# The x phase of a hybrid decoder block: V beside K in each run of keys, six banks, wider sums of squares

**Profile.** How to read it: one execution, slowest core, us unless ns; L and a number is a source line. 1 busy time by engine, 2 the same in 40 slices (tenths; PEclk the granted TensorE clock), 3 DMA queues, 4 the chain that set the end, 5 groups by cost and what they waited for, 6 DMA issues and landing times.

```text
span 678.1 us, 10813 instructions; the slowest of 8 cores (629.7 to 678.1 us)
## 1 busy us (share of the span) xinstructions
PE 636.4 (94%) x4546; PEld 589.1 (87%) x4546; DVE 300.5 (44%) x456; ACT 199.9 (29%) x310; POOL 224.6 (33%) x199
## 2 busy tenths in 40 slices
PE   1788899999999999999999999999999999999992
PEld 0555789988899988899988899999999999999991
DVE  2899652231432231432232342266776547554532
ACT  4753340011220011220011220066454546434320
POOL 2777851030530030530030510012056990033420
PEclk9999999999999999999999999999999999999996
DMA  7721300012010012020002010195544555556502
GB/s 196 230 94 47 94 32 1 7 57 63 1 63 1 15 49 62 1 63 1 26 38 64 5 59 1 31 321 177 181 161 145 175 177 177 177 177 211 190 5 67
DMA packets 22901, 61.71 MB, mean 91 GB/s; under 512 B 2226, under 2 KB 7346, under 8 KB 22834
## 3 DMA queue, kind: packets, MB, share of 16 engines
q1 hardware_dynamic: 22258, 60.31, 28.3%
q10 hardware_dynamic: 576, 0.52, 0.2%
HBM read 59.78 MB, written 1.05 MB: 90 GB/s over the span
## 4 chain that ended last, share of the span: by engine, by line
PE 82%; POOL 7%; DVE 6%; issue 3%; ACT 1%; DMA 0%; ACTq 0%; POOLq 0%; DVEq 0%
PE bank L1113 16%; PE bank L1115 15%; PE bank L1114 15%; PE bank L1103 8%; PE bank L1102 8%; PE bank L1104 8%; PE bank L1179 4%; PE bank L1154 4%; DVE core_x_lo_r L881 3%; PE bank L1162 2%; POOL core_yb L762 2%; POOL core_m L798 1%; POOL core_yb L804 1%; POOL core_yb_r L860 1%; POOL core_u L851 1%
## 5 line engine op out<-in xcount | busy, mean ns | idle before, releaser
L1113 PE MATMUL bank<-core_x_hi_r,core_w_hi_r 128*128 128x256 f32 (+1 forms) x704 | 230.4, 327 | 25.5 <-DVE core_x_lo_r L881 22.1
L1115 PE MATMUL bank<-core_x_hi_r,core_raw_r 128*128 128x256 f32 (+1 forms) x704 | 221.6, 315 | 0.0
L1114 PE MATMUL bank<-core_x_lo_r,core_w_hi_r 128*128 128x256 f32 (+1 forms) x704 | 221.3, 314 | 0.0
L1113 PEld LDWEIGHTS bank<-core_x_hi_r,core_w_hi_r 128*128 128x128 f32 x704 | 136.0, 193 | 39.7 <-issue 17.5
L1114 PEld LDWEIGHTS bank<-core_x_lo_r,core_w_hi_r 128*128 128x128 f32 x704 | 136.1, 193 | 9.1 <-issue 2.4
L1115 PEld LDWEIGHTS bank<-core_x_hi_r,core_raw_r 128*128 128x128 f32 x704 | 135.8, 193 | 8.2
L1102 PE MATMUL bank<-core_w_hi_r,core_x_hi_r 128*128 128x256 f32 x448 | 133.6, 298 | 0.0
L1104 PE MATMUL bank<-core_w_hi_r,core_x_lo_r 128*128 128x256 f32 x448 | 126.7, 283 | 0.0
L1103 PE MATMUL bank<-core_raw_r,core_x_hi_r 128*128 128x256 f32 x448 | 126.7, 283 | 0.0
L679 ACT ACTIVATE core_a<-bank 128x512 f32<-128x512 f32 (+2 forms) x40 | 19.7, 492 | 292.2 <-PE bank L1154 292.2
L892 DVE TENSOR_TENSOR core_raw_r<-core_raw,core_w_hi_r 128x1024 fp32r<-128x1024 f32 x64 | 84.5, 1321 | 14.7 <-ACT core_w_hi_r L657 14.7
(11 more groups left out here) (117 smaller groups left out, 826.0 us busy)
## 6 DMA issues: line engine op xcount, KB each, us to landing
core_raw<-w_all SPq DMA_DIRECT2D x81, 512.0 KB, 3.8
first_raw<-w_all SPq DMA_DIRECT2D x15, 512.0 KB, 3.8
core_x_raw<-xT SPq DMA_DIRECT2D x8, 512.0 KB, 5.6
first_x_raw<-xT SPq DMA_DIRECT2D x4, 512.0 KB, 10.5
core_o<-xT SPq DMA_DIRECT2D x8, 128.0 KB, 3.6
first_x_raw<-xT SPq DMA_DIRECT2D x2, 256.0 KB, 2.8
core_x_raw<-xT SPq DMA_DIRECT2D x2, 256.0 KB, 2.6
core_w_s<-w_s SPq DMA_DIRECT2D x1, 512.0 KB, 7.5
```

What stands on the lines that cost most here:

```text
L1113: pe.matmul(place, w_hi, hi, start=start, stop=False)
L1114: pe.matmul(place, w_hi, lo, start=False, stop=False)
L1115: ins = pe.matmul(place, w_lo, hi, start=False, stop=stop)
```

**Starting point.**

| what | value |
|---|---|
| time, median of 3 | 681.61 us (679.68 to 682.27) |
| profiled execution, its own time | 679.88 us |
| its span, core 2 | 678.1 us |
| next slowest cores | core 4: 661.2 us; core 3: 659.0 us; core 0: 658.8 us |
| PE busy (core 2) | 636.4 us, 94% of the span |
| VectorE (DVE), ScalarE (ACT), GpSimd (POOL) busy | 300.5, 199.9, 224.6 us |
| PE share of the chain that ended last | 82% |
| PE busy in 10:20, 20:30, 30:40, 40:50, 50:60 us | 4.87, 5.73, 8.55, 8.70, 7.61 us of 10 |
| VectorE busy in the same stretches | 6.42, 7.45, 10.00, 8.64, 9.19 us |
| VectorE scan of 512 logit columns (L997), mean | 1083 ns |

**Reference program.**

```python
# x (1, 2048, 1024) fp32; 8 heads of 128; chunks of 128 positions
h = rms_norm(x, norm_in)
u_a, v_a, z_a, q_b, k_b, v_b, z_b, gate_a, gate_b = split(h @ w_in)
y_a = gelu(u_a) * (tril(w_s) @ rms_norm(gelu(v_a), norm_v) + b_s) * silu(z_a)   # per chunk
y_b[t] = sum_(s<t) sigmoid(z_ts) * prod_(s<j<t)(1 - sigmoid(z_tj)) * v[s]       # z = q.k/sqrt(128)
merged = sigmoid(gate_a) * (y_a @ w_o_gmlp) + sigmoid(gate_b) * (y_b * silu(z_b)) @ w_o_sb
out = rms_norm(x + merged @ w_out, norm_final)
```

**Patch.**

- For the cores that hold two heads at a time, the x phase now computes, run by run, K of heads 0 and 1 by turns (each takes a quarter of its sum as the x chunk is ready), then V of both for each tile of the run. Q of heads 0 and 1 follows, then K of head 2. For a core that holds one head, K and V of head 0 take turns instead.
- In this phase the jobs use six PSUM banks by turns (the three of before, the two of logits and the one of the sum over keys).
- The first square of a run is written straight to the sum, 1024 columns wide; GpSimd adds three blocks of 1024 columns and then the two halves of 512, where it did seven adds of 512.
- x_hi and x_lo lie side by side by tile. Chunks of x waiting to be split lie in fewer buffers of their own and in the place where the last run's x will be.
- The first two weights are loaded with the first two chunks of x, in turns, from an input of their own; the splits of four weights belong to the x phase and are done by VectorE. The diagonal of the inverse root is an event of its own, after the next run's first chunk.

```diff
 PARTS = 4
 PROJ_BANKS, Z_BANKS, T_BANKS = 3, 2, 2
+X_BANKS = PROJ_BANKS + Z_BANKS + 1
 MOST_SLOTS, MOST_RAWS = 8, 7
-MOST_X_SLOTS = 7
+MOST_X_SLOTS = 9
 CHUNK_K = 2
...
+            self.x_weights = 2 * self.held
...
-        at = {}
+        at = {("vv", 0, a): -10.0 for a in range(self.keys)}
...
+    def x_phase(self):
+
+        ev = self.events
+        sources = [K, K + 1, V, V + 1] if self.pair else [K, V]
+        w = [self.weight(source, True) for source in sources]
+        ev += [("x", 0), ("split", 0), ("x", 1), ("split", 1), ("x", 2), ("x", 3)]
+        for t, run in enumerate(self.runs):
+            last = t + 1 == len(self.runs)
+            x = [[("x", (t + 1) * PARTS + i)] * (not last) for i in range(PARTS)]
+            jobs = [self.job("k", 0, w[0], run), self.job("k", 1, w[1], run) if self.pair else self.job("v", 0, w[1], run)]
+            order = [(p, j) for p in range(PARTS) for j in jobs]
+            if t == 0:
+                order[1], order[2] = order[2], order[1]
+            mm = [("mm", j, p) for p, j in order]
+            scaled = [("spread_rstd", t)] + [("evac", j) for j in jobs]
+            splits = [("split", self.x_weights + i) for i in range(2 if self.split_own else 1)] * last
+            if self.pair:
+                tiles = [self.job("vv", 0, w[-1], (tile, tile + 1)) for tile in range(*run)]
+                v = [self.parts(j)[:PARTS] for j in tiles]
+                read = [[("evac", j)] for j in tiles]
+                ev += mm + [("split", w[2]), ("split", w[3])] * (t == 0) + [("ss", t)]
+                ev += v[0] + x[0] + [("root", t)] + splits + v[1] + x[1] + scaled + read[0] + read[1]
+                for i in range(2, len(tiles)):
+                    ev += v[i] + x[i] + read[i]
+                for i in range(len(tiles), PARTS):
+                    ev += x[i]
+            else:
+                half = len(mm) // 2
+                if t == 0:
+                    ev += mm
+                else:
+                    ev += mm[:half] + before + mm[half:] + [("vturn", 0, t - 1)]
+                ev += [("ss", t)] + x[0] + [("root", t)] + splits + x[1] + x[2] + x[3]
+                before = scaled
+        return [] if self.pair else before
+
     def build_events(self):
         ev = self.events
         def own(kind, source, i):
             return self.parts(self.job(kind, i, self.weight(source + i, self.split_own)))
         main, eight, turn = [], range(KT), None
 
-        first = [self.weight(K + h, True) for h in range(self.held)]
-        ev += [("x", 0, 0), ("x", 0, 1)]
-        scaled = []
-        for t, run in enumerate(self.runs):
-            jobs = [self.job("k", h, w, run) for h, w in enumerate(first)]
-            after = [("x", t + 1, half) for half in range(2) if t + 1 < len(self.runs)]
-            after.insert(0 if self.pair else 1, ("ss", t))
-            ev += self.parts(jobs[0])[:PARTS] + scaled + after
-            for j in jobs[1:]:
-                ev += self.parts(j)[:PARTS]
-            scaled = [("spread_rstd", t)] + [("evac", j) for j in jobs]
+        scaled = self.x_phase()
+        if not self.pair:
+            turn = ("vturn", 0, len(self.runs) - 1)
         for h in range(HEADS):
             if h >= self.held:
                 w = self.weight(K + h, True)
                 events = [e for run in self.runs for e in self.parts(self.job("k", h, w, run))]
                 main += events[:2] + [turn] * (turn is not None) + events[2:]
             main += own("q", Q, h)
+            if h < self.held:
+                continue
...
-        lead = (PROJ_BANKS - self.held) * job
-        lead, main = main[:lead], main[lead:]
-        lead = [e for e in lead if e[0] == "mm"] + scaled + [e for e in lead if e[0] != "mm"]
-        ev += self.schedule(lead + main + first[:job])
+        if scaled:
+            ev += main[:PARTS] + scaled
+            main = main[PARTS:]
...
+        x_jobs = 1 + max(self.last_job[w] for w in range(self.x_weights))
+        self.bank_of = [j % X_BANKS if j < x_jobs else j % PROJ_BANKS for j in range(len(self.jobs))]
+        self.bank_before, held = [], {}
+        for j, bank in enumerate(self.bank_of):
+            self.bank_before.append(held.get(bank))
+            held[bank] = j
+        self.shown = sum(e[0] == "split" for e in self.events)
...
-        carve("x_hi", self.keys * tile_words)
-        carve("x_lo", self.keys * tile_words)
-        free = []
...
-        self.x_places = [at[a] + i * chunk for a, slots in (("a", 4), ("more_a", self.a_slots - 4)) for i in range(slots * CW // chunk)]
-        self.x_places += [at[f"w_hi{i}"] for i in range(self.held, self.early_slots)]
-        in_v = (at["vt"] - at["v"]) // chunk
-        self.n_squares = 2 + min(in_v, 1)
-        self.x_places += [at["v"] + i * chunk for i in range(1, in_v)]
-        del self.x_places[MOST_X_SLOTS:]
-        self.x_slots = len(self.x_places)
-        at.update((f"x_raw{i}", place) for i, place in enumerate(self.x_places))
+        ring = [at["a"], at["a"] + chunk] + [at["more_a"]] * (self.a_slots > 4)
+        a, b = self.runs[-1]
+        spare = ring + [at["x"] + a * 2 * tile_words + i * chunk for i in range(min(4, 2 * (b - a)))]
+        narrow = CHUNK_K * (b - a) * P
+        if 2 * narrow <= chunk:
+            ring = [place + i * narrow for place in ring for i in range(2)]
+        self.x_place, self.x_before = [], []
+        for c, (t, _) in enumerate(self.chunks):
+            last = t + 1 == len(self.runs)
+            place = ring[(c - PARTS * t) % len(ring)] if last else spare[c % len(spare)]
+            size = CHUNK_K * (self.runs[t][1] - self.runs[t][0]) * P
+            over = [d for d, (other, words) in enumerate(self.x_place) if other < place + size and place < other + words]
+            self.x_before.append(max(over, default=None))
+            self.x_place.append((place, size))
+        starts = sorted({place for place, _ in self.x_place})
+        first = [self.x_place[0][0], self.x_place[1][0]]
+        starts = first + [place for place in starts if place not in first]
+        self.x_sem = [starts.index(place) for place, _ in self.x_place]
+        self.x_loads = [self.x_sem[:c + 1].count(i) for c, i in enumerate(self.x_sem)]
+        self.in_last_x = max(c for c, (place, _) in enumerate(self.x_place) if place >= at["x"] and place < at["yb"])
+        at.update((f"x_raw{c}", place) for c, (place, _) in enumerate(self.x_place))
+        assert len(starts) <= MOST_X_SLOTS
 
...
-        if event[2] or j != (self.last_job[w] if w < self.held else min(self.first_job[w] + 1, self.last_job[w])):
+        if event[2] or w < self.x_weights or j != min(self.first_job[w] + 1, self.last_job[w]):
...
-        self.proj, self.z, self.t, self.y = banks[0:3], banks[3:5], banks[5:7], banks[7]
+        self.z, self.y, self.t = banks[3:5], banks[5], banks[6:8]
+        self.job_bank = [banks[b] for b in plan.bank_of]
...
-def load_first(sp, first, s, xT, w_all, gains):
+def load_first(sp, first, s, xT, w_first, gains):
 
     sp.dma_start(first.gains, gains).then_inc(s.gains_loaded, 16)
     for c, place in enumerate(first.x_raw):
         sp.dma_start(place.rearrange("p (k c) -> p k c", k=CHUNK_K),
                      xT[c * CHUNK_K:(c + 1) * CHUNK_K, :, 0:CW].rearrange("k p c -> p k c")).then_inc(s.x_loaded[c], 16)
-        if c == 0:
-            sp.dma_start(first.weight, w_all[K].rearrange("p (k c) -> p k c", k=KT)).then_inc(s.w_loaded["raw0"], 16)
+        sp.dma_start(first.weights[c], w_first[c].rearrange("p (k c) -> p k c", k=KT)).then_inc(s.w_loaded[f"raw{c}"], 16)
 
...
-        if c >= plan.x_slots:
-            sp.wait_ge(s.x_lo_done, c - plan.x_slots + 1)
-            sp.wait_ge(s.act_squared, c - plan.x_slots + 1)
-        place = m.x_raw[c % plan.x_slots][:, 0:CHUNK_K * (b - a) * P].rearrange("p (k c) -> p k c", k=CHUNK_K)
+        before = plan.x_before[c]
+        if before is not None:
+            sp.wait_ge(s.x_lo_done, before + 1)
+            sp.wait_ge(s.act_squared, before + 1)
+        place = m.x_raw[c][:, 0:CHUNK_K * (b - a) * P].rearrange("p (k c) -> p k c", k=CHUNK_K)
         sp.dma_start(place, xT[part * CHUNK_K:(part + 1) * CHUNK_K, :, a * P:b * P].rearrange("k p c -> p k c"))\
-            .then_inc(s.x_loaded[c % plan.x_slots], 16)
+            .then_inc(s.x_loaded[plan.x_sem[c]], 16)
...
-    early = 3
-    for c in range(len(first.x_raw), len(plan.chunks)):
+    for c in range(len(first.x_raw), PARTS):
         load_x(c)
-        if c == 3:
-            for w in range(1, early):
-                load_weight(w)
-    for w in range(early, len(plan.weights)):
+    for w in range(2, plan.x_weights):
+        load_weight(w)
+    for c in range(PARTS, len(plan.chunks)):
+        load_x(c)
+    for w in range(plan.x_weights, len(plan.weights)):
...
-        if i == plan.held:
-            act.wait_ge(s.x_lo_done, len(plan.chunks))
-            act.wait_ge(s.act_squared, len(plan.chunks))
```

(197 more changed lines are left out.)

10 lines of the change are left out of this document (2 added, 8 removed).

**Predicted.** The prediction took TensorE, busy 94% of the slowest core's span, as the bound, with only its 11.6 us of waits to win. 9 - 2 - 0.8 - 2 gave about 4 to 5 us less: 677.0 us, between 672 and 682.

**After the run.** Run time went down by 1.2%.

| | before | with the change |
|---|---|---|
| time, median | 681.94 us (679.68 to 682.53, 4 runs) | 672.69 us (669.95 to 672.90, 4 runs) |
| ratio | | 0.9876 (95% interval 0.984 to 0.9913) |
| profiled execution, its own time | 679.88 us | 669.95 us |
| its span, core 2 | 678.1 us | 668.2 us |
| first eviction of the mixer's V product (core 2, tile core_va) | 447.1 us | 439.5 us |

The account below looks back on a forecast made before the run.

Parts of the forecast that it names:

- the mechanism: x phase: V of the pair adds 11 us of TensorE per run against about 2 us of evictions, making it nearly TensorE-bound.
- the sum: Whole kernel: 9 us won back less 2, 0.8 and 2 us of costs, about 4 to 5 us less.
- VectorE splits x at about 1.7 us for 512 columns, so 13.7 us: x phase before the change: VectorE's splits take 13.7 us per full run against 11 us of K on TensorE.
- 9 of the 11.6 us back: TensorE's waits from its first matmul to 90 us: 9 of 11.6 us expected to be won back.
- 2 us for the three chains: x phase: chains from sum of squares to diagonal must fit behind two V tiles; 2 us taken off the gain.
- 0.8 us later start: Kernel start: x is worked ahead of the first weight, so TensorE starts 0.8 us later.
- 2 us at the end of the phase: End of x phase: query weights and K of head 2 await slots, head 0 logits are forced out; 2 us cost.
- The forecast's own way to be slower: Phase-end waits and VectorE falling behind in its in-order queue cost TensorE over 15 us, about 685 us; slower given 0.09.

**Why the prediction was right, and where its sum was off.**

The forecast was 677.0 us (672 to 682), faster; the kernel took 672.69 us against 681.94. The direction and the mechanism held, but the sum gave 4 to 5 us and the gain was 9.25, twice as much: the time lies only 0.7 us inside the range.

**The main cause.** VectorE's work for a run of four key tiles (eight splits of x, the diagonal, evictions) kept it busy for 15.4 of the 16.8 us that a run took, while K gives TensorE about 11 us of matmuls, so TensorE waited 11.6 us in the x phase. With V of the pair in each run TensorE is busy in the whole 24.1 us of a run (22 had been forecast), VectorE in 15.5 of them, and one wait of 2.0 us is left. Three runs bear this out. With V put back after the last run and the rest of the change kept, the kernel took 703.6 us, and TensorE waited 18.0 us in the phase. With the adds alone put back to 512 columns it took 673.7 us, so the gain does not need them. With the two sums and the narrow adds of before put back too, and V after the last run, 10.8 us of waits for splits stood there again and the time was 688.25 us, in one execution. Not all of the 14.5 us between the last two is the order: the later start, 2.0 us, and the lower clock, an estimated 3.8 us, are in it.

**"VectorE splits x at about 1.7 us for 512 columns, so 13.7 us" a run: too long.** 1.7 us is the split beside a GpSimd add; three of a run's eight stood alone at 0.74 us, and the eight took 10.5 us, less than the 11 us of K. VectorE was still what TensorE waited for, because the diagonal, the copy and the evictions go through the same engine in order. With the change VectorE was busy 15.5 to 15.9 us of a run, where 18 to 20 had been forecast.

**"9 of the 11.6 us back": right**, 9.6 came back.

**"2 us for the three chains" from the sum of squares to the diagonal: mis-sized.** No wait of TensorE stands at a chain; two tiles of V and the six banks cover them. With four banks V waited 11.0 us for K's eviction, so this cover is the banks' work as much as the order's.

**"0.8 us later start": right**, 15.92 us for 15.13.

**"2 us at the end of the phase": the size was 3.3 us, the cause half right.** TensorE waits 1.9 us for scans when the logits of head 0 are forced out, and 1.4 us for K's eviction. It waits for no query weight: the load and GpSimd's rest fit behind V and Q.

**The sum (4 to 5 us): what a wait costs was put too low.** Waits alone give 11.6 - 2.0 - 0.8 - 3.3 = 5.5 us, but the mixer's stage begins 7.6 us earlier (first eviction of its V product at 439.5 us for 447.1). The timeline tells why: after a wait the first matmuls of 512 columns stand 0.34 us apart instead of 0.23, and the table of waits counts only from the end of the last matmul before, 0.39 us behind its start, where the next would have started after 0.23. If every distance between single matmuls of 15 to 130 us is taken less 0.228 us (512 columns) or 0.12 us (256), 16.8 us are lost before and 9.0 us after, an estimate; less the later start, 7.0 us. That is most of the 7.6. The profiled spans differ by 2.3 us more, behind that point, and for this no experiment was made. Before, that execution had four stretches there with a granted clock of 0.81, together 31.5 us, and the changed kernel's had none. This is not the source of the gain: in most later executions of the kernel before core 2's mean clock was 0.989 to 0.994, as with the change, and its span still 674.9 to 679.8 us, against 668.2 to 671.2 us with the change. The later medians of the kernel before, 680.16 and 678.49 us, also say that 9.25 us is the upper end of the gain.

**What the prediction did not see.** The split takes 0.74 us when GpSimd is idle and as long as GpSimd's instruction when it is not. So making those adds wider was not neutral: alone in the kernel before it made the splits 1.75 us in the mean for 1.35, the phase's waits 16.6 us and the kernel 10 us slower (690.07 against 680.16 us), with a lower clock in it. V in each run hides this as well: with narrow and with wide adds the changed kernel takes 673.7 and 672.69 us. The forecast's own way to be slower, that the new waits would reach 15 us and the time 685 us, came about only where a part of the change was missing: 692.92 us with four banks.

**The clock, which it left out, would have decided on the other side.** In the kernel before and with the change TensorE is granted 1.00 through the x phase after its start. In each variant whose longest waits in the phase were 2.9 to 4.5 us, against 2 us, it fell to the lower level of 1.2 GHz in several stretches: a mean of 0.74 to 0.83 from 20 to 80 us with the wide adds alone. The waits of the kernel before, 2 us at most once it had started, stayed free of this. Of the loss of 10 us with the wide adds alone the clock can be some 8.8 us, an estimate: by so much the distances between matmuls in its stretches of 0.50, with no wait between, exceed 0.228 and 0.12 us; with V after the last run it is 9.7 us of 31. The share is not exact: a TensorE at full clock would have waited in part of that time, and VectorE in turn waited for TensorE's slower products. Nor was V in each run tried in the kernel before without the rest of the change.

**What to carry to other kernels.**

When TensorE waits for the engine that prepares its operands, look for independent TensorE work on operands that are already there (here V on the same x) and put it between the preparations; count the banks that this order needs, since with four instead of six the kernel was 13 us slower than before, in one execution, and not 9 us faster. Before a GpSimd instruction is made longer to save instructions, look at what VectorE does at that time, and price its work by rows with GpSimd busy and idle. Price the preparing engine by all the work that goes through it in a run (15.4 us here), not by its splits alone (10.5 us). And price a wait of TensorE above its length in the table of waits, by its restart and, where waits lengthen and recur, by its clock.

**What the runs showed of the hardware.**

- VectorE's split, which reads two operands from SBUF, takes 0.74 us for 512 columns alone, 1.71 us beside GpSimd adds of 512 columns and 2.86 us beside adds of 1024. GpSimd's adds of 1024 columns took 2.6 to 2.9 us beside it. VectorE's diagonal of 512 columns, a product of two operands in SBUF, went from 0.69 to 2.86 us in the same way. The Trainium skill, "SBUF — State Buffer", section "Who interferes with whom", says that a VectorE instruction with two SBUF inputs contends with a GpSimd instruction that reads SBUF, and calls the shared port pair an exclusive lock. The trace agrees: VectorE does one split per add, at the pace that the length of GpSimd's instruction sets.
- TensorE's granted clock fell to half in the variants whose longest waits in the x phase were 2.9 to 4.5 us, and not with those of about 2 us in the kernel before; mean 0.74 to 0.94 from 20 to 80 us. The Trainium skill, "TensorE: Matmul & The Clock Gate", section "What's actually happening", calls the throttled state the default that activity releases. The rows agree in that each of the stretches of 0.50 in the x phase began in a wait of TensorE or within 1.2 us behind one; a wait of 1.96 us with the change was followed by none.
- A first matmul of 512 columns behind a wait is followed after 0.34 us instead of 0.23 us, at a granted clock of 1.00.
